# Conv statistics of an encoder layer: GpSimd adds pairs of groups, one mean product per pair

**Profile.** One profiled execution on the slowest core, in us unless ns is written; L12 is line 12 of the kernel. 1 busy time (PEld: TensorE's weight loads), 2 busy tenths in 40 slices (PEclk: granted clock), 3 DMA queues, 4 the chain that ended last, 5 costly groups with the idle time before them and its releaser, 6 DMA issues.

```text
span 589.6 us, 13055 instructions; the slowest of 8 cores (583.0 to 589.6 us)
## 1 busy us (share of the span) xinstructions
PE 553.4 (94%) x4848; PEld 304.3 (52%) x4848; DVE 242.0 (41%) x411; ACT 354.7 (60%) x469; POOL 167.5 (28%) x180
## 2 busy tenths in 40 slices
PE   1799999999999799999989999999999999999994
PEld 1354444444444344445656666666666666655441
DVE  1576112443456776495412222222222222226665
ACT  2564211211100122692789999999999999966443
POOL 2232000066686955000033333333333333330000
PEclk9999999999999999999999999999999999999998
DMA  8967945230309190005790000000000000032334
GB/s 170 302 209 121 205 93 118 46 63 1 73 8 202 25 195 2 1 1 201 162 255 30 3 2 2 2 1 3 3 1 3 2 2 2 2 109 107 143 147 175
DMA packets 16205, 47.00 MB, mean 80 GB/s; under 512 B 3216, under 2 KB 7312, under 8 KB 14864
## 3 DMA queue, kind: packets, MB, share of 16 engines
q1 hardware_dynamic: 12592, 34.56, 18.1%
q0 software_dynamic: 3264, 11.54, 12.5%
q10 hardware_dynamic: 288, 0.07, 0.1%
HBM read 43.01 MB, written 8.39 MB: 87 GB/s over the span
## 4 chain that ended last, share of the span: by engine, by line
PE 56%; ACT 33%; issue 6%; DMA 3%; DVE 1%; POOL 1%; ACTq 1%; DVEq 0%; POOLq 0%
ACT Eb L415 31%; PE PA L191 23%; PE PA L198 10%; PE PA L342 6%; PE PB L236 5%; PE PB L342 3%; DMA wsl<-w_in 3%; PE PB L302 2%; PE PA L284 1%; PE PA L271 1%; PE PB L271 1%; PE PB L168 1%; ACTq L414 1%; PE PB L242 1%; PE PB L244 1%
## 5 line engine op out<-in xcount | busy, mean ns | idle before, releaser
L415 ACT ACTIVATE Eb<-PA 128x1024 bf16<-128x1024 f32 x256 | 235.4, 1115 | 15.0 <-PE PA L284 14.7
L302 PE MATMUL PB<-Vg,Eb 128*128 128x129 bf16 x2048 | 160.6, 221 | 2.6 <-issue 2.3
L302 PEld LDWEIGHTS PB<-Vg,Eb 128*128 128x128 bf16 x2048 | 116.3, 98 | 56.5 <-issue 56.3
L191 PE MATMUL PA<-hT,wsl 128*128 128x512 bf16 x640 | 138.3, 379 | 0.1
L284 PE MATMUL PA<-QT,KT 64*128 64x256 bf16 x1024 | 100.9, 271 | 1.6 <-ACT Eb L415 1.1
L191 PEld LDWEIGHTS PA<-hT,wsl 128*128 128x128 bf16 x640 | 62.5, 98 | 75.8 <-issue 0.6
L578 DVE RECIPROCAL small<-PB 128x4 f32<-128x4 f32 x32 | 5.9, 183 | 158.0 <-PE PB L302 158.0
L198 PE MATMUL PA<-wsl,hT 128*128 128x512 bf16 x256 | 59.9, 389 | 5.0 <-DMA wsl<-w_in 3.6
L702 POOL TENSOR_TENSOR at_t<-at_o 128x512 f32<-128x512 f32 x16 | 16.6, 1038 | 151.9 <-DVE at_o L586 151.9
L284 PEld LDWEIGHTS PA<-QT,KT 64*128 64x128 bf16 x1024 | 36.4, 93 | 30.0 <-issue 2.8
L393 ACT ACTIVATE csq<-cT 128x512 bf16<-128x512 f32 x16 | 10.1, 630 | 63.6 <-DVE cT L545 57.0
(11 more groups left out here) (90 smaller groups left out, 510.0 us busy)
## 6 DMA issues: line engine op xcount, KB each, us to landing
xf<-x SPq DMA_DIRECT2D x16, 512.0 KB, 19.6
xr<-x SPq DMA_DIRECT2D x16, 512.0 KB, 8.4
out<-xr SPq DMA_DIRECT2D x15, 512.0 KB, 2.6
wsl<-w_in POOLq DMA_DIRECT2D x7, 1024.0 KB, 12.5
u<-uT SPq DMA_DIRECT2D x32, 64.0 KB, 4.2
QT<-yt SPq DMA_DIRECT2D x16, 128.0 KB, 6.1
KT<-yt SPq DMA_DIRECT2D x16, 128.0 KB, 4.1
wpw<-w_pw POOLq DMA_DIRECT2D x4, 512.0 KB, 15.1
```

What stands on the lines that cost most here:

```text
L191: ins = pe.matmul(PA[:, g % 4, :], lhsT=wsl[:, slot, dt, col * 128:(col + 1) * 128], rhs=hT[:, dt, tc * 512:(tc + 1) * 512], start=(dt == ...
L302: ins = pe.matmul(PB[:, 2 * st + q2, j * 256:j * 256 + 129], lhsT=Eb[:, g % 3, j, kp * 256 + q2 * 128:kp * 256 + (q2 + 1) * 128], rhs=Vg[: ...
L415: act.activation(out=Eb[:, g % 3, :, :], in_=PA[:, 2 * (g % 2):2 * (g % 2) + 2, :], func=AF.Exp, scale=0.125).then_inc(s_e, 1)
```

**Old kernel.**

| what | value |
|---|---|
| the profiled execution | 590.65 us |
| its span on the slowest core (core 5) | 589.6 us |
| spans of the 8 cores | 583.0 to 589.6 us |
| TensorE busy, share of the span | 553.4 us, 94% |
| ScalarE busy | 354.7 us, 60% |
| VectorE busy | 242.0 us, 41% |
| GpSimd busy | 167.5 us, 28% |
| granted TensorE clock, core 5, 204.90 to 209.10 us | 0.69 of full |
| the same on core 0 | 1.00 of full |

**Task.**

```python
def layernorm(x, g, b, eps=LN_EPS):
    xf = x.astype(jnp.float32)
    mu = jnp.mean(xf, axis=-1, keepdims=True)
    var = jnp.mean(jnp.square(xf - mu), axis=-1, keepdims=True)
    y = (xf - mu) * lax.rsqrt(var + eps)
    return (y * g.astype(jnp.float32) + b.astype(jnp.float32)).astype(x.dtype)

def conformer_conv_branch(a_val, a_glu, conv_w, conv_b, ln_g, ln_b, w_pw, b_pw):
    u = a_val * jax.nn.sigmoid(a_glu)
    u = lax.conv_general_dilated(
        u, conv_w[:, None, :], window_strides=(1,),
        padding=[(CONV_PAD, CONV_PAD)],
        dimension_numbers=("NWC", "WIO", "NWC"),
        feature_group_count=CONV_WIDTH) + conv_b
    u = layernorm(u, ln_g, ln_b)
    u = jax.nn.silu(u)
    return jnp.einsum("bsc,ce->bse", u, w_pw) + b_pw
```

**Change tried.** GpSimd no longer copies each group. For each pair of neighbouring groups it adds the two f32 tiles and writes their sum in bf16. TensorE makes the mean product once per pair, with the odd group's statistics; the product of the squares stays one per group. The two `cb` buffers now hold pairs.

```diff
         def stat(g):
-            pe.wait_ge(s_cb, g + 1)
-            pe.matmul(PB[:, 2, :], lhsT=phm[:], rhs=cb[:, g % 2, :], start=(g == 0), stop=(g == NGR - 1))
+            if g % 2 == 1:
+                pe.wait_ge(s_cb, g // 2 + 1)
+                pe.matmul(PB[:, 2, :], lhsT=phm[:], rhs=cb[:, g // 2 % 2, :], start=(g == 1), stop=(g == NGR - 1))
             pe.wait_ge(s_csq, g + 1)
             pe.matmul(PB[:, 3, :], lhsT=phm[:], rhs=csq[:, g % 2, :], start=(g == 0),
                       stop=(g == NGR - 1)).then_inc(s_sm, 1)
...
-        for g in range(NGR):
-            pool.wait_ge(s_cv, g + 1)
-            if g >= 2:
-                pool.wait_ge(s_sm, g - 1)
-            pool.tensor_copy(out=cb[:, g % 2, :], in_=cT[:, g, :]).then_inc(s_cb, 1)
+        for pr in range(NGR // 2):
+            pool.wait_ge(s_cv, 2 * pr + 2)
+            if pr >= 2:
+                pool.wait_ge(s_sm, 2 * pr - 2)
+            pool.tensor_tensor(out=cb[:, pr % 2, :], in0=cT[:, 2 * pr, :], in1=cT[:, 2 * pr + 1, :],
+                               op=ALU.add).then_inc(s_cb, 1)
```

**Estimate beforehand.** TensorE was taken as the bound where the change acts, stopping twice for GpSimd's copy. On core 5, 1.3 + 3.2 - 0.3 = 4.2 us less gave 586.4 us, range 584.6 to 588.6 us.

**Outcome.** Faster: a run takes 0.58% less time than it did.

The changed kernel takes 587.40 us (median of 20 runs), the kernel before 590.39 us (20 runs beside them). The ratio is 0.9942, with a 95% interval of 0.9928 to 0.9955: 0.6% faster. That is 3.0 us by the two medians and 3.4 us by the ratio. (Runs in which a whole die, four of the eight cores, ran at a lower clock are left out of every ratio.) The profiled execution took 585.27 us.

A forecast was written before the change was run, and what follows sets the result against it.

The forecast's parts named there:

- Six mean products of 0.21 us each give 1.3 us: Steady part of the convolution stage: eight mean products go, six count at 0.21 us each, 1.3 us gained.
- The first stop gives 3.2 us on core 5, of which 1.9 would come at full clock: TensorE's first wait for GpSimd: fourth convolution fills it, fifth starts near 205.8 instead of 208.97; 3.2 us gained, 1.9 without clock.
- The last stop loses 0.3 us: End of the stage: final sum takes about 1.3 us, the copy 0.61 after starting 0.4 late; 0.3 us lost.
- The 4.2 us of core 5 stood for the kernel: Whole kernel: 4.2 us less on core 5, about 3 on full-clock cores, one of them (587.4 us) then near the slowest.
- Everything behind the stage simply starts earlier: After the convolution stage: the gate's projection and attention simply start earlier; no separate size given.
- The sums have some 4 us from VectorE's write to the product: Steady part: GpSimd's sums have some 4 us from VectorE's write to the product, so they hold up nothing between.
- The strongest rival, contention with VectorE, at 592.5 us: Bands and evictions lengthen some 0.5 us, period 2.6 not 2.3, 4 us over 14 groups; slower by over 0.3%: chance 0.03.

**Why the prediction was right, and where it missed.**

The forecast was 586.4 us with a range of 584.6 to 588.6, faster; the kernel takes 587.40 us. The direction held, and so did the mechanism at the first stop, which the prediction named as the largest term. The size of the gain was 3.0 us where 4.2 were forecast.

**The main cause.** The gain is mainly one of order. The mean product of group 0 no longer stands ahead of the fourth convolution, so that 2 us of work fill a wait for GpSimd, which is still adding rotary terms and issuing loads. TensorE's stop at this place went from 1.95 us (3.49 on two of the eight cores) to 0.18. Of the 2.6 us that the convolution stage (from the start of the first convolution to the start of the last square product) gained on a core whose GpSimd was on time, 1.7 lie there, 1.3 are the products saved behind it, and 0.4 were lost at the last sum.

Four kernels show it. With the order changed alone and all 16 products kept, the stage took 39.4 us instead of 41.3, and the kernel was 0.5% faster (ratio 0.9953, 0.9934 to 0.9971). With the change made for all groups but the first pair, which kept its two copies and the wait ahead of the fourth convolution, the stage took 40.4 us, and 38.7 when the first pair was changed too. With the eight products gone but TensorE waiting for the first sum, which takes longer than a copy, ahead of the fourth convolution, the stop grew to 2.60 us, the clock fell, the stage took 42.5 us and the ratio was 1.0002. And with GpSimd made one sum later in the changed kernel, the stop was 2.92 us and the gain gone (1.0009 of the time before).

**Six mean products of 0.21 us each give 1.3 us.** Right. From the fifth to the sixteenth convolution the stage went from 26.15 to 24.85 us. With single copies for the first pair and sums for the rest, the stage took 40.4 instead of 41.3 us: the 1.3 us less the loss at the end.

**The first stop gives 3.2 us on core 5, of which 1.9 would come at full clock.** The second figure, which also stood for the cores of full clock, was nearly right: the way from the first convolution to the fifth went from 10.75 to 9.05 us, a gain of 1.7. The first cannot be judged directly. It took GpSimd to come free as late as core 5 showed, 8.0 us behind the first convolution, in the changed kernel too. But that lateness was a race lost by 0.01 us between GpSimd's last rotary sum and a VectorE band (the instruction that builds one group's weights; each holds the other up), in code that the change does not touch. On six cores of before, and on all 16 profiled of the changed kernel, the sum began first, and GpSimd reached its first operand 6.8 us behind the first convolution. In the profiles of before, of the changed kernel (two) and of the four kernels made from them without added work for GpSimd, 4 of 56 cores lost the race. So 13.6 us against 9.05 overstates what the change does on a late core; 1.2 us of the difference are the race. An estimate from these rows, 9.05 + 1.2, is 10.3 us on a core still late, a gain of 3.3 and close to the 3.2; no profile of the changed kernel has such a core.

**The last stop loses 0.3 us.** Right: from the sixteenth convolution to the last square product, 4.44 became 4.80 us, since the last sum takes 1.26 us where the copy took 0.61.

**The 4.2 us of core 5 stood for the kernel.** This is the step that failed. The sum was worked out for the profiled slowest core and put down as the kernel's gain, although the same text said that cores of full clock gain about 3. They gained 2.6 us of stage, six of the eight, and the measured 3.0 us is near to that. The time is that of whichever core is slowest. A shorter stage on the two late cores only moves the maximum down to the next core, and where that one stands is set to a large part behind the stage, which took between 348.0 and 350.7 us on the cores of one execution of the changed kernel: on the two slowest cores the clock fell behind a pause of TensorE at the start of attention (mean granted clock 0.96 over 40 us), on the other six it stayed full there. The mean over the cores' spans, which does not hang on one core, fell by 2.8 us (586.0 to 583.2) on the chip where both were run side by side.

**Everything behind the stage simply starts earlier.** Nothing in the changed kernel's traces speaks against it: what follows the stage took 347.6 to 351.2 us before and 348.0 to 350.7 after. But a shorter stage did not always show in the time. With the four load issues moved behind the fourth copy the stage was 1.4 us shorter on every core and the mean of the cores 1.4 us less, but the slowest core's time was the same within the interval. Why was not settled.

**The sums have some 4 us from VectorE's write to the product.** Too large. The first sum behind the stop had 2.66 us from its start to its product and took 2.25, so 0.4 us were left; later ones had 2.9 to 3.3 us. That they held up nothing came out, but with less room than was counted on.

**The strongest rival, contention with VectorE, at 592.5 us.** Its period was to grow from 2.3 to 2.6 us a group; it went from 2.38 to 2.26 (26.15 and 24.85 us over 11 groups). The price given does not follow exactly from its terms: 590.4 + 4 + 0.3, less 1.9 or 3.2 for the first stop, is 592.8 or 591.5 us. The contention is real but hides in slack, and much of it was there before. The sums beside the bands took 2.25 or 2.19 us instead of 1.26, where the copies of before took 1.54 instead of 0.61; three bands of the steady part took 1.76 us instead of 1.35. On core 0 VectorE was busy for 0.5 us more in all, and a band is needed only four groups later. No product of the steady part had idle time ahead of it.

**What to carry to other kernels.**

Ahead of counting what an instruction costs, look where in the in-order program it stands: the first mean product, moved behind the next piece of independent work, was worth 1.7 us, more than the 1.3 us of the products taken away. Where a helper engine comes late to its first operand, put the consumer one stage later, or give the helper less to do ahead of it. Check the cores one by one, since the same wait can be 1.95 us on one and 3.49 on the next. And take the gain for a multi-core time from the typical core: a slow core's own loss, repaired, uncovers the next.

**What the runs showed of the hardware.**

- VectorE's band (both inputs in SBUF) and GpSimd's sum exclude each other for nearly the whole instruction, in the order of their starts: 1.27 us for the sum and 2.46 for the band one way, 2.46 and 1.35 the other, turned round by some hundredths of a microsecond. The records show the blocked one as busy, not as waiting. A copy begun 0.27 us behind a band was held up too, 1.54 against 0.61 us alone.
- Four load issues of GpSimd held it for 2.6 us, more than two of its sums.
- The granted clock behind a stop of TensorE is not a function of the stop's length alone. Behind a stop of 1.95 us it stayed full on six cores of before and on six of the kernel with single copies for the first pair, and fell on one core of the latter; behind 2.92 us it stayed full on two cores and fell on six. A fall there cost 1.4 to 1.8 us of the stage (42.2 against 40.4, and 42.8 to 43.1 against 41.4), more than the products saved. The Trainium skill ("TensorE: Matmul & The Clock Gate", Part 1) describes a clock gate set by how busy the engine has lately been, which runs free of the kernel's own start; these rows agree in that equal stops had unequal ends.
